# Two heads' attention scores issued in turn on TensorE, with a new order of the attention stage

## The chip, the cores and the metric

The kernel runs on the 8 cores of one Trainium2 chip. Every core runs the same program and computes the output of its own 128 of the 1024 token rows; the cores exchange nothing. A core has TensorE (PE in the profile; PEld is its weight load), VectorE (DVE), ScalarE (ACT), GpSimd (POOL) and SyncE (SP), which issues the DMAs. The metric is the device time of the slowest core in microseconds, as a median over runs.

## The reference, cut to what matters

One layer of a hybrid block on `x` (1024 x 1024, float32). The mixer has three branches: a state-space mixer of width 256, dilated window attention with 6 heads of 64, and forgetting attention with 6 heads of 64.

```
h = rms_norm(x, g_pre_mix);  proj = h @ w_in
u_ssm, qkv_dsa, qkv_fox, f_logit = split(proj)
y_ssm = s5_mixer(u_ssm, ...)                       # scan over the sequence, gelu, gate
y_dsa = dilated_attention(q * 64**-0.5, k, v)      # 6 heads; three patterns of window and dilation,
                                                   # weighted by the softmax of their log-sum-exps
log_f = log_sigmoid(f_logit + b_f);  cum = cumsum(log_f)
# forgetting attention, 6 heads, causal:
p = softmax(q @ k.T * 64**-0.5 + cum_q - cum_k);  y_fox = p @ v
mixed = [rms_norm(y_ssm) | rms_norm(y_dsa) | rms_norm(y_fox)] * g_mix
x = x + rms_norm(mixed @ w_out, g_post_mix)
gate, up = split(rms_norm(x, g_pre_ffn) @ w_gate_up)
x = x + rms_norm((silu(gate) * up) @ w_down, g_post_ffn)
```

## The kernel before, in words

All large products are in float32 precision made of three products: each operand is split into a high and a low half (`..._hi`, `..._lo`), and `three` (L1448) issues high times high, low times high and high times low into one PSUM accumulation (L1450 to L1452 in the profile). The high half is a copy on ScalarE, the low half a subtraction on VectorE or GpSimd.

**Attention.** The 12 heads are units u = 0 to 11: 0 to 5 dilated (704 keys seen), 6 to 11 forgetting (1024 keys). Two heads make a pair n = 0 to 5. The keys of a pair are one 128-row tensor with channels on partitions: the even head on partitions 0 to 63, the odd one on 64 to 127, and the queries alike. `keys(n, b)` projects half b of the columns of a pair (8 input tiles by three products, 24 in all). Then VectorE scales it into `kf` (`key_evac`), ScalarE makes `k_hi` and GpSimd `k_lo`.

A unit's way through the engines:
- `scores(u)` on TensorE: queries by keys in 64 rows, three products for each half, and for forgetting heads two small mask products (L1635).
- `row_max(u)` on VectorE (L1060): adds the bias (`lnc` for the dilated heads; for the others `fb`, the cumulated gates, brought by DMA) and reduces to the negative maximum `nm`, in place in PSUM.
- `exp_row(u)` on ScalarE (L633): the exponential into `pr`, with its sum.
- `transposed(u)` on TensorE (L1648): 6 or 8 transposes of `pr` into banks 4 and 5.
- `probs_high(u)` on ScalarE and `probs_low(u)` on VectorE: split the transposed rows into `pt`.
- `outputs(u)` on TensorE (L1661): rows by values, into bank 6. `out_copy(u)` on ScalarE copies them to `ot`.
- `turned(u)` on TensorE (L1679, L1680): two small products that turn the output. `head_out(u)` on VectorE divides by the sum.

`pr`, `pt`, `ot` and `kf` exist once, so each step of one head waits for that of the head before.

**Other work among the heads.** `queries(slot_hi, slot_lo)` and `queries_transposed(1)` make the queries of pairs 3 to 5; `values(m, ...)` the values of the forgetting heads. Both take their weights from `slot_raw`, split by `slot_high` (ScalarE), `slot_low` on VectorE (second half of the input tiles) and `slot_low` on GpSimd (first half). `cumulated` on VectorE makes the cumulated gates from which SyncE loads `fb`. `mixed([k])` is the output projection's part of input tile k; its weights are the first panels of a stream of 512 KB panels, each split by `panels_high` and `panels_low`. After the attention come the rest of the projection and the gated feed-forward part, on the same stream.

**What sets the order.** There is no scheduler. Each engine runs its own list, written out by hand in loops over n (PE from L1715, DVE from L1138, ACT from L683, SP from L424), and waits on semaphores. PSUM has 8 banks of 512 columns: in the attention stage 0 and 1 for keys, 2 and 3 for one head's scores, 4 and 5 for transposed rows, 6 for outputs, 7 for turned rows, transposed queries and small products. On SP, `load_bias(0)` waits for six row maxima.

Of the kernel before, what the change touches and what calls it, by code (L numbers as in the profile page):

```python
# [28 lines left out]
NH = 6  # L29
# [78 lines left out]
def block_kernel(nc, x_t, x_own, valid, lnc_dram, gains, ffn_gains, gain_rows, w_u, w_q, w_vd, w_vf, w_k, w_panels,  # L108
# [5 lines left out]
    with ctx:  # L114
# [167 lines left out]
        SCORE_BANK = [2] * (UNITS - 1) + [0]  # L282
        VF_BANK = [(0, 1, 7)[m % 3] for m in range(NT)]
# [19 lines left out]
        def key_psum(n, b):  # L303

            return ps[:, b if n else 7 - b, key_bank(n, b)]
# [118 lines left out]
        def _(sync):  # L424
# [82 lines left out]
        def _(act):  # L507
# [57 lines left out]
            def query_high(n):  # L565
                act.wait_ge(qt_mm, n + 1)
                act.activation(q_hi[:], ps[:, 7, 0:ATT_W].rearrange("p (i n) -> p i n", n=P), ACT.Copy,
                               scale=DH ** -0.5).then_inc(q_high, 1)
# [114 lines left out]
            for n in range(PAIRS):  # L683
                if n == 3:
                    query_high(1)
                if 1 <= n < PAIRS - 1:
                    key_high(n + 1, 0)
                if n == 2:
                    act.wait_ge(s5_dve, S5_DVE["y5_gated"] + 1)
                    squares(SSM, yn[:], junk)  # L690
                if n >= 1:
                    out_copy(2 * n - 2)
                    probs_high(2 * n - 1)
                if n == 1:
                    act.wait_ge(s5_pe, S5_PE["gt_mm"] + 1)
                    act.activation(gt[:], ps[:, 7, SSM_W:2 * SSM_W].rearrange("p (k n) -> p k n", n=P),
                                   ACT.Copy).then_inc(s5_act, 1)
                if n == 2:
                    query_copy(1)
                if n == PAIRS - 1:  # L700
                    panels_high(0, 1)
                if n:
                    exp_row(2 * n)
                if n == PAIRS - 1:
                    panels_high(1, 2)
                if 2 <= n < PAIRS - 2:
                    key_weight_high(n + 2)
                if 1 <= n < PAIRS - 2:
                    key_high(n + 1, 1)
                if n == 1:  # L710
                    act.wait_ge(s5_dve, S5_DVE["glu_sum"] + 1)
                    act.activation(sgl[:], sgl[:], ACT.Exp, scale=-1.0).then_inc(s5_act, 1)
                if n == 2:
                    norm_seed(act, SSM)
                if n >= 1:
                    out_copy(2 * n - 1)
                probs_high(2 * n)
                exp_row(2 * n + 1)
                if n == 0:
                    act.wait_ge(s5_dve, S5_DVE["y5_sum"] + 1)  # L720
                    act.activation(yn[:], yn[:], ACT.Gelu_apprx_tanh).then_inc(s5_act, 1)
                    act.preload_act_table_set("natural_log_exp_and_others")
                if n == 1:

                    act.wait_ge(f_dve, 1)
                    act.activation(fz[:, 1, :], fz[:, 1, :], ACT.Exp).then_inc(f_act, 1)
                    act.wait_ge(f_act, 1)
                    act.activation(fz[:, 1, :], fz[:, 1, :], ACT.Ln, bias=one[0:NH, 0:1]).then_inc(f_act, 1)
# [8 lines left out]
                if n == 3:  # L737
# [3 lines left out]
                    for m in range(NT):  # L741
                        value_high(1, m, VF_BANK[m])
# [1209 lines left out]
```

## Time and profile before

| | |
|---|---|
| Runs, us | 365.62, 367.95, 376.44 |
| Median | 367.95 |
| The profiled execution | 367.39 |
| Its span, slowest core (3); fastest (6) | 365.6; 362.5 |
| TensorE busy | 339.2 us, 93% |
| VectorE busy | 265.3 us, 73% |
| ScalarE busy | 196.1 us, 54% |
| GpSimd busy | 109.1 us, 30% |
| DMA queue of SyncE, share of 16 engines | 51.2% |
| Mean granted clock of TensorE, core 3 | 0.967 |

The profiled execution's time is that of the device from start to end; the span is from the first to the last instruction of the slowest core, 1.8 us less. On core 3 the state-space part fills the time up to about 140 us together with the first projections, attention follows to about 260 us, and the feed-forward part takes the rest.

### The profile page before, as it was taken

How to read it: one execution, taken by the hardware profiler on the slowest of the kernel's cores; microseconds unless marked ns; L12 is line 12 of the kernel's file. 1: busy time of each engine (PE TensorE's matmuls, PEld its weight loads, DVE VectorE, ACT ScalarE, POOL GpSimd, SP SyncE). 2: the span in 40 equal slices, each digit the busy share in tenths (PEclk: the TensorE clock that was granted, in tenths of full speed). 3: DMA queues.
4: the chain of work that ended last, by engine and by line, in shares of the span. 5: the costliest groups of instructions: out<-in, count | busy, mean ns of one | idle time of the engine just before them, and what ended most of it. 6: DMA issues, size and time to landing. Idle time of an engine off the chain costs nothing.

```text
span 365.6 us, 5062 instructions; the slowest of 8 cores (362.5 to 365.6 us)
## 1 busy us (share of the span) xinstructions
PE 339.2 (93%) x1868; PEld 292.2 (80%) x1868; DVE 265.3 (73%) x375; ACT 196.1 (54%) x319; POOL 109.1 (30%) x148
## 2 busy tenths in 40 slices
PE   4699779999988999999999999998899999999993
PEld 4588679999968979887999988786686888888882
DVE  3698797899998538864611124597899989999963
ACT  4796546312016536354511123588888677777742
POOL 5899999990246521073100010000000000000000
PEclk9699998999999699999999999999899999999997
DMA  6995300002504310583100069666999999999701
GB/s 91 346 344 174 116 1 2 2 2 77 213 2 115 117 57 3 175 204 140 60 0 2 0 179 301 268 188 228 294 330 354 332 350 279 335 347 340 251 2 58
DMA packets 18701, 60.98 MB, mean 167 GB/s; under 512 B 2280, under 2 KB 4328, under 8 KB 18676
## 3 DMA queue, kind: packets, MB, share of 16 engines
q1 hardware_dynamic: 18676, 60.66, 51.2%
q8 instruction: 15, 0.25, 0.3%
q14 instruction: 10, 0.08, 0.1%
HBM read 60.10 MB, written 0.55 MB: 166 GB/s over the span
## 4 chain that ended last, share of the span: by engine, by line
PE 67%; DVE 25%; issue 3%; DMA 2%; ACT 2%; SPq 0%; DVEq 0%; ACTq 0%
PE ps L1450 20%; PE ps L1451 18%; PE ps L1452 18%; DVE tm L836 4%; DVE split_a L836 3%; DMA u_raw<-w_u 2%; PE ps L1661 2%; PE ps L1648 2%; DVE zz L983 2%; DVE hs L836 2%; DVE zz L836 1%; DVE split_c L836 1%; DVE slot_lo L836 1%; DVE e L836 1%; ACT slot_hi L657 1%
## 5 line engine op out<-in xcount | busy, mean ns | idle before, releaser
L1299 POOL TENSOR_TENSOR k_lo<-kf,k_hi 128x512 fp32r<-128x512 f32 (+2 forms) x11 | 16.8, 1531 | 85.5 <-ACT k_hi L582 85.5
L1450 PE MATMUL ps<-slot_hi,op_hi 128*128 128x384 f32 (+1 forms) x120 | 41.9, 349 | 0.0
L1451 PE MATMUL ps<-slot_lo,op_hi 128*128 128x384 f32 (+1 forms) x120 | 41.1, 342 | 0.0
L1452 PE MATMUL ps<-slot_hi,op_lo 128*128 128x384 f32 (+1 forms) x120 | 41.0, 342 | 0.0
L1450 PE MATMUL ps<-op_hi,kw_hi 128*128 128x512 f32 (+2 forms) x96 | 36.3, 378 | 1.8 <-DVE kf L836 1.7
L1451 PE MATMUL ps<-op_lo,kw_hi 128*128 128x512 f32 (+2 forms) x96 | 35.2, 367 | 0.0
L1452 PE MATMUL ps<-op_hi,kw_lo 128*128 128x512 f32 (+2 forms) x96 | 35.2, 366 | 0.0
L942 DVE SCALAR_TENSOR_TENSOR vs<-ps,rn,vs 128x384 fp32r<-128x384 f32 x14 | 8.6, 618 | 28.3 <-ACT vs L558 28.1
L582 ACT ACTIVATE k_hi<-kf 128x512 fp32r<-128x512 f32 (+2 forms) x12 | 6.7, 561 | 36.2 <-DVE kf L836 36.1
L836 DVE TENSOR_TENSOR split_a<-panel_raw,split_a 128x1024 fp32r<-128x1024 f32 x21 | 24.9, 1219 | 0.8 <-ACT split_a L681 0.8
L1450 PEld LDWEIGHTS ps<-slot_hi,op_hi 128*128 128x128 f32 x120 | 23.0, 192 | 0.3 <-issue 0.2
L1451 PEld LDWEIGHTS ps<-slot_lo,op_hi 128*128 128x128 f32 x120 | 23.0, 192 | 0.0
L1452 PEld LDWEIGHTS ps<-slot_hi,op_lo 128*128 128x128 f32 x120 | 22.8, 190 | 0.0
L1450 PEld LDWEIGHTS ps<-op_hi,kw_hi 128*128 128x128 f32 x96 | 18.9, 197 | 4.6 <-issue 1.9
L558 ACT ACTIVATE vs<-ps,rn 128x384 fp32r<-128x384 f32 x14 | 8.1, 579 | 26.7 <-PE ps L1452 26.7
L681 ACT ACTIVATE split_a<-panel_raw 128x1024 fp32r<-128x1024 f32 x21 | 21.4, 1054 | 0.0
L1452 PEld LDWEIGHTS ps<-op_hi,kw_lo 128*128 128x128 f32 x96 | 18.8, 196 | 2.5
L1451 PEld LDWEIGHTS ps<-op_lo,kw_hi 128*128 128x128 f32 x96 | 18.9, 197 | 2.1
L836 DVE TENSOR_TENSOR pt<-ps,pt 128x512 fp32r<-128x512 f32 (+1 forms) x24 | 14.3, 620 | 8.0 <-ACT pt L642 7.8
L633 ACT ACTIVATE pr<-ps,nm 128x704 f32<-128x704 f32 (+1 forms) x12 | 11.8, 984 | 13.2 <-DVE nm L1060 13.2
L1450 PE MATMUL ps<-op_hi,uh 128*128 128x512 f32 x32 | 13.9, 433 | 5.1 <-DVE ul L836 5.1
L642 ACT ACTIVATE pt<-ps 128x512 fp32r<-128x512 f32 (+1 forms) x24 | 12.1, 542 | 11.8 <-PE ps L1648 11.5
(337 smaller groups left out, 987.2 us busy)
## 6 DMA issues: line engine op xcount, KB each, us to landing
panel_raw<-w_panels SPq DMA_DIRECT2D x30, 512.0 KB, 9.3
more<-w_panels SPq DMA_DIRECT2D x14, 512.0 KB, 13.9
raw_d<-w_panels SPq DMA_DIRECT2D x14, 512.0 KB, 11.7
xt<-x_t SPq DMA_DIRECT2D x8, 512.0 KB, 9.5
raw_m<-w_panels SPq DMA_DIRECT2D x7, 512.0 KB, 10.9
kw_raw<-w_k SPq DMA_DIRECT2D x6, 512.0 KB, 3.8
fb<-cum_scratch SPq DMA_DIRECT2D x6, 512.0 KB, 7.6
raw_h<-w_panels SPq DMA_DIRECT2D x5, 512.0 KB, 12.7
```

What stands on the lines that cost most here:

```text
L558: act.activation(vs[:, m, :, 0:DH], ps[:, bank, 0:ATT_W].rearrange("p (h d) -> p h d", d=DH), ACT.Copy, scale=rn[:, m:m + 1]).then_inc(v_h ...
L633: act.activation(pr[:, cols], two_banks(SCORE_BANK[u])[:, at], ACT.Exp, scale=-1.0, bias=nm[:, u:u + 1], accum_out=den[:, u:u + 1]).then_i ...
L642: act.activation(pt[:, m, 0, :], two_banks(4).rearrange("p (k n) -> p k n", n=P)[:, m], ACT.Copy).then_inc(pt_high, 1)
L681: act.activation(panel(i)[0], raw(i), ACT.Copy).then_inc(panel_high, 1)
L836: return dve.tensor_tensor(out, a, b, op)
L942: dve.scalar_tensor_tensor(out=vs[:, m, :, DH:2 * DH], in0=ps[:, bank, 0:ATT_W].rearrange("p (h d) -> p h d", d=DH), scalar=rn[:, m:m + 1] ...
L983: return dve.tensor_tensor_scan(out=row, data0=decay[:].rearrange("p j c -> p (j c)"), data1=row, initial=0.0, op0=ALU.mult, op1=ALU.add)
L1299: return pool.tensor_tensor(out, a, b, op)
L1450: pe.matmul(out, w_hi, x_hi, start=first, stop=False)
L1451: pe.matmul(out, w_hi, x_lo, start=False, stop=False)
L1452: return pe.matmul(out, w_lo, x_hi, start=False, stop=last)
L1648: last = pe.transpose(ps[:, 4 + b, tok(m % 4)], pr[:, tok(m)], ident[:])
```

## The change

The scores of pairs 2 to 5 are issued by a new function `pair_scores(n)`: for each half of the keys, each of the three products is issued for the even head (partitions 0 to 63) and then for the odd one (64 to 127). The even head's scores go to banks 2 and 3 as before, the odd head's to banks 0 and 1. So the keys of later pairs go to bank 7 (both halves, one after the other, which is why a key half waits for the evacuation of the one before), the turned rows of heads 2 to 11 to bank 4 (between the low half of the next head's `pt` and the next transposes), the transposed queries to bank 7 in one and bank 3 in the other case, the output projection to banks 7 and 3, and the mixed rows' transposes to banks 7 and 2. The loops over pairs are written out, and the steps of the heads are in a new order. On SyncE the loads of two biases stand ahead of those of the mixing row and of `xo`.

```diff
-        SCORE_BANK = [2] * (UNITS - 1) + [0]
-        VF_BANK = [(0, 1, 7)[m % 3] for m in range(NT)]
+        PAIRED = 2
+        SCORE_BANK = [0 if u % 2 and u >= 2 * PAIRED else 2 for u in range(UNITS)]
+        VF_BANK = [(2, 3, 0)[m % 3] for m in range(NT)]
+        QT_BANK = (7, 3)
+        Z_BANK = (7, 3)
...
-            return ps[:, b if n else 7 - b, key_bank(n, b)]
+            if n == 0:
+                return ps[:, 7 - b, key_bank(n, b)]
+            return ps[:, b if (n, b) < (PAIRED + 1, 1) else 7, key_bank(n, b)]
+
+        def turned_psum(u):
+
+            return ps[:, 7 if u < 2 * PAIRED - 2 else 4, 0:DH]
...
-            sync.dma_start(mix_row[:], gain_rows[0].partition_broadcast(P)).then_inc(mix_in, 16)
-            sync.dma_start(xo[:], x_own).then_inc(tail_rows_in, 16)
             load_bias(1)
             sync.wait_ge(max_done, NH)
             load_bias(0)
+            sync.dma_start(mix_row[:], gain_rows[0].partition_broadcast(P)).then_inc(mix_in, 16)
+            sync.dma_start(xo[:], x_own).then_inc(tail_rows_in, 16)
...
+            def pair_scores(n):
+
+                pe.wait_ge(q_split, n // 3 + 1)
+                pe.wait_ge(exp_done, 2 * n)
+                if n == PAIRED:
+                    pe.wait_ge(k_evac, 2 * n + 3)
+                if n == PAIRS - 2:
+                    pe.wait_ge(v_split, DIL_TILES + NT)
+                for b in range(2):
+                    pe.wait_ge(k_low, 2 * n + b + 1)
+                    causal = n >= PAIRS // 2 and b == 1
+                    cols = key_cols(n, b)
+                    rows_ = [slice(DH * s, DH * (s + 1)) for s in range(2)]
+                    out = [ps[:, SCORE_BANK[2 * n + s] + b, key_bank(n, b)] for s in range(2)]
+                    for i, (q_part, k_part) in enumerate(((q_hi, k_hi), (q_hi, k_lo), (q_lo, k_hi))):
+                        for s in range(2):
+                            last = pe.matmul(out[s], q_part[rows_[s], n % 3, :], k_part[rows_[s], n % 2, cols], start=i == 0,
+                                             stop=i == 2 and not causal)
+                    if causal:
+                        for s in range(2):
+                            for m in range(2):
+                                last = pe.matmul(ps[:, SCORE_BANK[2 * n + s] + b, HALF - (2 - m) * P:HALF - (1 - m) * P],
+                                                 ident_b[:], mask_b[:], start=False, stop=m == 1)
+                last.then_inc(qk_done, 2)
...
+            pair_scores(2)
+            turned(2)
+            outputs(3)
+            keys(3, 1, range(KT // 2))
+            transposed(4)
+            keys(3, 1, range(KT // 2, KT))
+            turned(3)
+            outputs(4)
+            queries_transposed(1)
+            transposed(5)
+            keys(4, 0, range(KT // 2))
+
+            pair_scores(3)
+            keys(4, 0, range(KT // 2, KT))
+            turned(4)
+            outputs(5)
+            transposed(6)
+            keys(4, 1)
+            turned(5)
...
+            for m in range(NT):
...
+                values(m, VF_BANK[m], slice(0, ATT_W))
+            keys(5, 0, range(KT // 2))
+            outputs(6)
+            transposed(7)
+
+            pair_scores(4)
...
+            pair_scores(5)
+            turned(8)
+            outputs(9)
+            transposed(10)
+            pe.transpose(ps[:, 2, 0:P], ya[:, tok(2)], ident[:]).then_inc(mix_mm, 1)
+            pe.wait_ge(mix_split, 1)
             mixed([0])
-            outputs(UNITS - 2)
-            transposed(UNITS - 1)
-            turned(UNITS - 2)
+            turned(9)
+            outputs(10)
+            transposed(11)
             mixed([1])
-            outputs(UNITS - 1)
+            turned(10)
+            outputs(11)
```

How it moves instructions is shown at three places; line numbers of the changed kernel differ from those before by 9 on ScalarE, by 25 on VectorE and by 41 and more on TensorE.

TensorE at the scores of pair 2, before:

```order
L1450 MATMUL ps<-k_hi,q_hi 128x448 [waits k_low,exp_done,q_split]
L1451 MATMUL ps<-k_lo,q_hi 128x448
L1452 MATMUL ps<-k_hi,q_lo 128x448
L1450 MATMUL ps<-k_hi,q_hi 128x256 [waits k_low]
L1451 MATMUL ps<-k_lo,q_hi 128x256
L1452 MATMUL ps<-k_hi,q_lo 128x256
```

and after:

```order
L1675 MATMUL ps<-k_hi,q_hi 128x448 [waits k_evac,k_low,exp_done,q_split]
L1675 MATMUL ps<-k_hi,q_hi 128x448
L1675 MATMUL ps<-k_lo,q_hi 128x448 x2
L1675 MATMUL ps<-k_hi,q_lo 128x448 x2
L1675 MATMUL ps<-k_hi,q_hi 128x256 [waits k_low]
L1675 MATMUL ps<-k_hi,q_hi 128x256
L1675 MATMUL ps<-k_lo,q_hi 128x256 x2
L1675 MATMUL ps<-k_hi,q_lo 128x256 x2
L1743 MATMUL ps<-ident,ot 128x64 [waits pt_low,y_done,ot_done]
L1744 MATMUL ps<-ident,ot 128x64
```

The six products of head 4 became twelve, of heads 4 and 5 in turn; the turned rows of head 2 follow at once, where a whole block of keys stood before.

ScalarE around the high half of the values' weights (`slot_hi`), before, with the exponentials of head 5 (704 columns) ahead of it:

```order
L642 ACTIVATE pt<-ps 128x4x128 [waits pt_mm]
L633 ACTIVATE pr,den<-ps,nm 128x704 [waits pt_mm,max_done]
L657 ACTIVATE slot_hi<-slot_raw 128x4x384 [waits slot_in]
L657 ACTIVATE slot_hi<-slot_raw 128x4x384
L567 ACTIVATE q_hi<-ps 128x384 [waits qt_mm]
L582 ACTIVATE k_hi<-kf 128x512 [waits qk_done,k_evac]
```

and after, with the exponentials of heads 6 and 7 (1024 columns) ahead of it:

```order
L642 ACTIVATE pr,den<-ps,nm 128x1024 [waits pt_mm,max_done]
L591 ACTIVATE k_hi<-kf 128x512 [waits qk_done,k_evac]
L658 ACTIVATE ot<-ps 128x256 [waits yt_mm,pv_done]
L651 ACTIVATE pt<-ps 128x4x128 [waits pt_mm,pv_done]
L651 ACTIVATE pt<-ps 128x4x128 [waits pt_mm]
L642 ACTIVATE pr,den<-ps,nm 128x1024 [waits pt_mm,max_done]
L666 ACTIVATE slot_hi<-slot_raw 128x4x384 [waits slot_in]
L666 ACTIVATE slot_hi<-slot_raw 128x4x384
L591 ACTIVATE k_hi<-kf 128x512 [waits qk_done,k_evac]
```

The split moved behind two more heads' exponentials and the copies of head 6.

VectorE after, from row maximum 6 on (1024 columns); `rden` and `ya` are `head_out(4)` and then `head_out(5)`:

```order
L1085 ISA ps,nm<-ps,fb 128x1024 [waits fb_in0,qk_done]
L1085 ISA nm 128x1
L1096 RECIPROCAL rden<-den 128x1 [waits exp_done]
L1100 TENSOR_SCALAR ya<-ps,rden 128x64 [waits yt_mm,dve_chain]
L1085 ISA ps,nm<-ps,fb 128x1024 [waits fb_in1,qk_done]
L1085 ISA nm 128x1
L861 TENSOR_TENSOR kf<-ps,rb 128x512 [waits k_low,k_mm]
L861 TENSOR_TENSOR pt<-ps,pt 128x4x128 [waits pt_high] x2
L861 TENSOR_TENSOR slot_lo<-slot_raw,slot_hi 128x4x384 [waits w_high]
L861 TENSOR_TENSOR kf<-ps,rb 128x512 [waits k_low,k_mm]
L1096 RECIPROCAL rden<-den 128x1 [waits exp_done]
L1100 TENSOR_SCALAR ya<-ps,rden 128x64 [waits yt_mm,dve_chain]
```

Before, the key evacuation `kf` stood directly behind row maximum 6, and the low half `slot_lo` ahead of it, behind `head_out(3)`.

## Rows read from the trace of the kernel before

**Rows 1.** Waits of TensorE, core 3, 140 to 260 us: us in total, times, longest.

```profile
PE ps L1450 <- DVE split_a L836: 2.2, 2, 1.7
PE ps L1450 <- DVE q_lo L949: 0.6, 1, 0.6
PE ps L1774 <- DVE kf L836: 0.3, 1, 0.3
```

**Rows 2.** Windows, core 3: length, busy PE PEld DVE ACT POOL, PEclk, DMA, GB/s.

```profile
237.00:258.00 21.00, 18.79 (x110) 15.74 (x109) 17.95 (x34) 17.86 (x31) 0.00 (x0) 1.00 0.67 214
282.00:360.00 78.00, 77.43 (x344) 62.55 (x344) 66.95 (x73) 54.90 (x71) 0.00 (x0) 1.00 0.80 268
```

**Rows 3.** Timeline of TensorE, core 3: start, duration in us, engine, line, operation.

```profile
146.63 0.46 PE L1450 MATMUL ps<-k_hi,q_hi 64*128 64x448 f32 x1
...
147.78 0.50 PE L1450 MATMUL ps<-op_hi,kw_hi 128*128 128x512 f32 x1
...
153.48 0.33 PE L1679 MATMUL ps<-ident,ot 128*128 128x64 f32 x2
...
154.74 0.47 PE L1450 MATMUL ps<-k_hi,q_hi 64*128 64x448 f32 x1
...
165.38 0.50 PE L1450 MATMUL ps<-k_hi,q_hi 64*128 64x512 f32 x1 [0.59 <-DVE q_lo L949]
...
166.99 0.29 PE L1635 MATMUL ps<-mask_b,ident_b 128*128 128x128 bf16 x2
167.08 0.48 PE L1450 MATMUL ps<-op_hi,kw_hi 128*128 128x512 f32 x1
```

**Rows 4.** The same, state-space part: products of 32 rows by 128 columns.

```profile
77.32 1.43 PE L1588 MATMUL ps<-uo,bbt 32*64 32x128 f32 x64
```

**Rows 5.** Timelines of ScalarE and VectorE, core 3, heads 3 and 4.

```profile
143.91 0.86 ACT L642 ACTIVATE pt<-ps 128x256 fp32r<-128x256 f32 x2
...
153.60 0.19 ACT L633 ACTIVATION_READ_ACCUMULATOR pr<-ps,nm 128x1 f32 x1
...
150.95 1.00 DVE L836 TENSOR_TENSOR pt<-ps,pt 128x256 fp32r<-128x256 f32 x2
```

**Rows 6.** Timelines, core 3: splits of the values' weights, first value product.

```profile
158.14 2.87 ACT L657 ACTIVATE slot_hi<-slot_raw 128x1536 fp32r<-128x1536 f32 x2
...
159.71 3.53 POOL L1299 TENSOR_TENSOR slot_lo<-slot_raw,slot_hi 128x1536 fp32r<-128x1536 f32 x1 [1.27 <-ACT slot_hi L657]
...
161.04 3.82 DVE L836 TENSOR_TENSOR slot_lo<-slot_raw,slot_hi 128x1536 fp32r<-128x1536 f32 x1 [2.51 <-ACT slot_hi L657]
...
118.55 1.74 DVE L836 TENSOR_TENSOR slot_lo<-slot_raw,slot_hi 128x1536 fp32r<-128x1536 f32 x1
...
176.96 0.42 PE L1450 MATMUL ps<-slot_hi,op_hi 128*128 128x384 f32 x1
```

**Rows 7.** Groups by shape, 140 to 240 us: busy, mean ns, idle before.

```profile
L1060 DVE CUSTOM_DVE_ANT_0 ps<-ps,fb 128x1024 f32<-128x1024 f32 x6 | 7.4, 1229 | 6.4 <-PE ps L1635 6.4
L633 ACT ACTIVATE pr<-ps,nm 128x1024 f32<-128x1024 f32 x6 | 6.7, 1120 | 5.8 <-DVE nm L1060 5.8
```

**Rows 8.** Timeline of ScalarE, core 3: key copy and copies of `pt`.

```profile
217.40 0.63 ACT L582 ACTIVATE k_hi<-kf 128x512 fp32r<-128x512 f32 x1 [5.73 <-DVE kf L836]
...
218.20 1.08 ACT L642 ACTIVATE pt<-ps 128x512 fp32r<-128x512 f32 x2
```

**Rows 9.** Windows of core 0, columns as in rows 2.

```profile
100.00:104.00 4.00, 0.40 (x2) 0.02 (x1) 3.93 (x5) 1.36 (x2) 1.15 (x1) 0.92 0.00 0
104.00:110.00 6.00, 5.91 (x26) 5.68 (x27) 5.75 (x5) 0.58 (x1) 3.39 (x3) 0.50 0.00 0
```

**Rows 10.** Windows of core 1, columns as in rows 2.

```profile
102.00:105.00 3.00, 0.44 (x3) 0.21 (x2) 2.97 (x4) 1.36 (x2) 1.45 (x2) 1.00 0.00 0
106.00:109.00 3.00, 3.00 (x16) 3.00 (x15) 3.00 (x1) 0.00 (x0) 2.05 (x1) 0.50 0.00 0
```

**Rows 11.** DMA issues, 140 to 185 us: KB each, median us to landing.

```profile
fb<-cum_scratch SPq DMA_DIRECT2D x4, 512.0 KB, 6.3
```

More of the change, by code:

```diff
@@ new lines, in _ @@
+            key_high(3, 0)
+            out_copy(2)
+            probs_high(3)
+            act.wait_ge(s5_dve, S5_DVE["y5_gated"] + 1)
+            squares(SSM, yn[:], junk)
+            query_copy(1)
+            out_copy(3)
+            exp_row(4)
+            key_weight_high(4)
+            probs_high(4)
+            exp_row(5)
+            norm_seed(act, SSM)
+            key_high(3, 1)
+            out_copy(4)
+            query_high(1)
+            probs_high(5)
+            exp_row(6)
+            key_high(4, 0)
@@ new lines, in _ @@
+            out_copy(5)
+            probs_high(6)
+            exp_row(7)
+            act.wait_ge(slot_in, 48)
+            slot_high()
+            key_high(4, 1)
+            key_weight_high(5)
+            act.wait_ge(y_done, NH)
+            squares(DSA, ya[:, 0:ATT_W], junk)
+            norm_seed(act, DSA)
+            for m in range(NT):
+                value_high(1, m, VF_BANK[m])
+            out_copy(6)
+            probs_high(7)
+            exp_row(8)
+            key_high(5, 0)
@@ new lines, in _ @@
+            tt(yn[:], yn[:], sgl[:], ALU.mult).then_inc(s5_dve, 1)
+            head_out(1)
+            key_evac(3, 0)
+            probs_low(3)
+            norm_mean(dve, link, SSM, SSM_W)
+            cumulated()
+            row_max(4)
+            head_out(2)
+            row_max(5)
+            probs_low(4)
+            key_evac(3, 1)
+            head_out(3)
+            query_low(1)
+            probs_low(5)
+            row_max(6)
+            head_out(4)
+            row_max(7)
+            key_evac(4, 0)
@@ new lines, in _ @@
+            for m in range(NT):
+                value_low(1, m, VF_BANK[m])
+            probs_low(7)
+            row_max(8)
+            row_max(9)
+            key_evac(5, 0)
+            head_out(6)
+            probs_low(8)
+            head_out(7)
+            key_evac(5, 1)
+            dve.wait_ge(k_high, 2 * PAIRS)
+            tt(k_lo[:, 1, half(1)], kf[:], k_hi[:, 1, half(1)].bitcast(f32), ALU.subtract).then_inc(k_low, 1)
+            mixed_low(0, slice(0, 4), quarters(7))
+            probs_low(9)
@@ L1495, in queries_transposed @@
                 for i in range(3):
[L1496 removed]
+                    last = pe.transpose(ps[:, QT_BANK[n], tok(i)], qt[:, tok(i)], ident[:])
                 last.then_inc(qt_mm, 1)
@@ L1788, in _ @@
-            pe.wait_ge(mix_split, 2)
-            pe.wait_ge(exp_done, UNITS - 1)
+            scores(1)
+            transposed(0)
+            keys(2, 1)
+            outputs(0)
+            transposed(1)
+            pe.wait_ge(s5_act, S5_ACT["gelu_done"] + 1)
+            for k in range(2):
+                last = pe.transpose(ps[:, 7, SSM_W + k * P:SSM_W + (k + 1) * P], yn[:, tok(k)], ident[:])
+            last.then_inc(s5_pe, 1)
+            scores(2)
+            keys(3, 0, range(KT // 2))
@@ new lines, in _ @@
+            pe.wait_ge(s5_act, S5_ACT["gt_done"] + 1)
+            pe.wait_ge(row_in, 32)
+            for k in range(2):
+                last = pe.matmul(ps[:, 7, 0:SSM_W], gt[:, k, :], wg[:, k, :], start=k == 0, stop=k == 1)
+            last.then_inc(s5_pe, 1)
+            turned(0)
+            outputs(1)
+            scores(3)
+            transposed(2)
+            turned(1)
+            keys(3, 0, range(KT // 2, KT))
+            outputs(2)
+            transposed(3)
+            pe.wait_ge(w_split, 5)
@@ new lines, in _ @@
+            transposed(7)
+            pair_scores(4)
+            keys(5, 0, range(KT // 2, KT))
+            turned(6)
+            outputs(7)
+            transposed(8)
+            keys(5, 1, range(KT // 2))
+            turned(7)
+            keys(5, 1, range(KT // 2, KT))
+            outputs(8)
+            pe.wait_ge(att_scaled, 1)
+            pe.wait_ge(s5_dve, S5_DVE["y5_scaled"] + 1)
+            pe.wait_ge(k_evac, 2 * PAIRS)
+            for k in range(4):
+                src = yn[:, tok(k)] if k < 2 else ya[:, tok(k - 2)]
+                last = pe.transpose(ps[:, 7, tok(k)], src, ident[:])
```

323 lines of the change are left out of this document (111 added, 212 removed).

## Prediction, made before the changed kernel ran

> **What bounds the kernel now.** I read the views in the order stages, waits, timelines. From 282 us on TensorE is busy for 77.43 of 78 us [rows 2]: a shift of what comes before it passes on to the end. From 237 to 258 us it has 18.79 of 21 us. In the attention stage between, the list of waits shows how little there is to take: from 140 to 260 us TensorE waited 0.6 us for the low half of the queries, 0.3 us for a key evacuation, and 2.2 us for two panel splits in the tail [rows 1]. So TensorE's own work is the bound from 141 to 237 us, and everything else (row maxima, exponentials, splits) hides behind it. That is what the change touches from both sides: it takes matmul time out, and it moves the work that hid the others.
>
> **The scores in turn.** A head of pair 2 takes TensorE from 146.63 to 147.78, 1.15 us; a head of pairs 3 to 5 takes 165.38 to 167.08, 1.70 us, its two mask products about 0.1 us of it (166.99 to 167.08) [rows 3]. Now the two heads' products alternate between partitions 0 to 63 and 64 to 127 and write two different banks. No row shows 64-row products of two heads side by side. The nearest is the 64 products of 32 rows by 128 columns, in turn on four row groups and into four banks: 1.43 us, 22 ns each [rows 4], while the 24 key products of 512 columns take 5.70 us, 147.78 to 153.48, 0.24 us each [rows 3]. At that 0.46 ns per column, 128 columns one after the other would take 59 ns, so row groups do run together. The bounds are therefore no gain (one after the other) and one head for free. I take the second, as the nearest row shows it: the paired block of pair 2 takes 1.15 us instead of 2.3, those of pairs 3 to 5 take 1.70 plus 0.1 for the second head's masks, 1.8 instead of 3.4. Saved: 1.15 + 3 x 1.6 = 5.95 us. Half as many score blocks also mean four fewer changes between 64-row and 128-row products, at some 0.1 us on each side (the score block of pair 2 follows 1.26 us after the turned rows and outputs before it, 153.48 to 154.74 [rows 3], which is 1.1 us elsewhere): 0.6 us. The waits for the queries and the key evacuation go, 0.9 us [rows 1], and one transpose leaves the stretch, 0.1 us. Plus 0.25 us for the keys of pair 4, which before waited for their weights' low half. In all TensorE's work up to the last scores shrinks by 7.8 us, half before the values, half after.
>
> The Trainium skill's page "TensorEngine Tiling (Array Packing)", section "PSUM Bottleneck", speaks against the change: tiling makes TensorE faster and not the evacuation of PSUM, which may become the bound. By that rule part of the saving is handed back as waits for row maxima and exponentials; without it the whole 7.8 us would stand. The next part finds the places by rows.
>
> **First wait: exponentials of head 4.** Before, scores, a whole key block (5.70 us, 147.78 to 153.48), and the second head's scores lay between the scores of head 4 and its transposes. Now it is the paired block 1.15, turned rows and outputs 1.1 and half a key block 2.85: TensorE is there at 146.63 + 5.1 = 151.75. The exponentials of head 4 end at 153.79 (153.60 + 0.19) [rows 5], behind the cumulated gates on VectorE, which nothing in the change shortens. The squares on which those wait now follow head 3's copies (0.86 us a pair), while VectorE's subtractions of head 3 (1.00 us a pair [rows 5]) move ahead of them: I take 0.3 us later, 154.1. **TensorE waits 2.4 us.**
>
> **Second wait: bank 7.** From 154.1: transposes 0.7, half a block 2.85, turned and outputs 1.1, query transposes 0.25, transposes 0.7, half a block 2.9, paired block 1.8: the scores of pair 3 end at 164.4. VectorE takes row maximum 6 (1.23 us [rows 7]), and then `head_out(4)`, which now stands ahead of row maximum 7 and waits for turned rows that TensorE issues after half a key block, at 167.4. So row maximum 7 starts at about 168.2 and the evacuation of keys (4,0) ends at 170.15. Keys (4,1) use the same bank 7 and wait for it, while TensorE is ready at 169.35: **0.8 us.** They end at 175.9, turned rows at 176.25.
>
> **Third wait: the value weights.** `slot_high` and `slot_low(1)` now stand behind the exponentials of head 7 on ScalarE. That engine sits until 170.15 in the key copy, then needs 1.9 us for key, `ot` and `pt` copies (217.40 to 219.28 [rows 8]) and 1.1 us for the exponentials [rows 7]: `slot_high` starts at 173.1. Before, from its start at 158.14 to the end of VectorE's half of the split at 164.86 it took 6.72 us [rows 6]. So the values start at 179.85 and not at 176.25: **3.6 us.** VectorE's half took 3.82 us here beside GpSimd's 3.53 us, and 1.74 us where GpSimd had not started first [rows 6]; the shorter price would give 2.0 us, the lower bound. The Trainium skill's page "SBUF — State Buffer", section "Who interferes with whom", says that of VectorE with two SBUF inputs and GpSimd the second to issue blocks until the first finishes. By that rule it is GpSimd's end plus 1.74, again 179.85; without it 178.2. The change keeps GpSimd first, so row and rule agree on the longer.
>
> In sum to the values: 3.9 saved, 6.8 lost, 179.85 against 176.96 [rows 6], 2.9 us later. From there to the last scores 3.9 saved and no new wait (each evacuation has a half block of keys or the outputs before it): 1.0 us ahead.
>
> **Tail.** Both heads' row maxima of pair 5 now come after one block. Exponentials 10 end about 2.65 us after it (1.23 and 1.12 [rows 7], and the short reads behind each, 0.19 on ScalarE [rows 5], some 0.3 together); TensorE has turned rows and outputs, 1.5 us: wait 1.15. The first panel's split stands behind two row maxima and `head_out(8)`: 0.55. The low half of `pt` 11 stands behind two panel splits: 0.85. The 0.5 us panel wait of before goes: 2.05 lost. The sum stands at +1.1 us against before, from there on PE-bound: 367.4 + 1.1 = 368.5.
>
> **The clock.** What the waits do to it must be added. On core 0 TensorE is busy for 0.40 us of the 4 from 100 to 104, and runs at 0.50 (1.2 GHz) from 104 to 110 [rows 9]. On core 1 it is busy for 0.44 of 3 us and runs at 0.50 from 106 to 109 [rows 10]. A wait of 1.7 us in the tail [rows 1] has no fall behind it, 237 to 258 us stand at 1.00 [rows 2]. Here 2.4 and 3.6 us are new, with dense matmuls behind each. The shorter fall, 3.2 us at half speed, costs 1.6 us; the longer, 6 us, costs 3.0; none costs 0. I take the short one after both waits, as the gaps are the size of core 1's and core 0's: 3.2 us. **Forecast 368.5 + 3.2 = 371.7 us.**
>
> **Edits without a price.** Biases ahead of the mixing row: the two loads land 6.3 us (median) after issue [rows 11]; issued at about 156.5 they land ahead of 164.4, at worst 0.9 us late. The mixing row itself is first needed after `head_out(5)`, over 15 us later, behind the keys. Turned rows in bank 4 wait for the low half of the next head's `pt`; in the walk above those end 1 to 2 us ahead of the half key block, which is their cover. The other bank numbers move no instruction.
>
> The profiled execution took 367.39 us against a median of 367.95 (365.62 to 376.44); the sum is against the former. About 2%, 7.4 us, is what a measurement of this kernel tells from no change.
>
> **Rivals.**
> - *Clock stays up* (17%). For it: the 1.7 us gap without a fall. Against it: core 1's 2.6. 368.5 us.
> - *The gaps don't open* (5%). All gates are ready when TensorE comes; then 7.8 saved, 2.05 lost in the tail: 361.7. For it only that waits are few now; against it the exponentials at 153.79. Faster by over 2% would need the tail's waits gone as well.
> - *Heads don't overlap* (10%): 5.95 comes back, but 1.15 of it inside the first wait, which falls to 1.3 us and then costs no clock: 371.7 + 4.8 - 1.6 = 374.9. For it: no row has 64-row pairs. Against it: rows 4.
> - *Slower by over 2%: half clock for long* (20%). If each wait is followed by 6 us at 0.50, as on core 0, that is 6.0 instead of 3.2, and the tail's 1.15, 0.55 and 0.85 close together make a third fall of 1.6: 368.5 + 7.6 = 376.1. It decides from 6.8 us of loss on, that is 13.6 us at half clock in all. The slowest of eight cores counts, which speaks for it; that before shows no fall from 130 to 258 us speaks against it.
>
> **Numbers.** The forecast has 48%, its own range 369.5 to 374.5 (VectorE's split free of GpSimd 1.6 less; falls of either length). The range 366.5 to 376.5 leaves out the open gates (5%), the upper part of the long falls (7%) and the edges of others (6%). Faster by 2% (under 360.6): a part of the open gates, 2%. Slower by 2% (over 375.3): 12% of the long falls and 4% of the heads one after the other, 16%. Same: 82%.
>
> **What would show it.** In the profile after: paired score products at about 0.23 us per two, not per one; a wait of TensorE of 2.4 us for ScalarE's exponentials, one of 0.8 us for `kf` and one near 3.6 us for `slot_lo`; the first value product about 33 us after the scores of pair 2; a granted clock of 0.50 behind the first and third. It is wrong if the value weights are split before the keys (4,1) end, or if the clock stays at 1.00 and the end falls under 367.

## The result, and the profile after

The changed kernel took 374.60 us (median of 10 runs) against 368.14 us: a ratio of 1.0192, 95% interval 1.0159 to 1.0224. It is slower by 1.9%; whether by more than 2% the interval leaves open. The forecast was 371.7 us in a range from 366.5 to 376.5, and 369.5 to 374.5 for the forecast itself. On some chips used here most runs, also of the kernel before, had one die at a lowered clock, so the tables below give beside each ratio the median span of the four cores of a die whose clock was not lowered: 363.7 us before, 369.6 us changed.

The profiled execution's spans run from 366.9 (core 4) to 374.0 us (core 2); before they ran from 362.5 to 365.6. The slowest core has thus moved away from the others. Core 4 is read first, since from 90 us to the scores of pair 2 it lost as much to half clock as before the change (5.1 us). Starts of the same instructions on it, in us:

| Stretch of core 4 | before | changed | difference |
|---|---|---|---|
| start to first score product of pair 2 | 143.95 | 145.88 | +1.9 |
| to the first value product | 30.28 | 32.33 | +2.05 |
| to the last value product of `slot_hi` by `op_hi` | 33.41 | 34.96 | +1.55 |
| to the first score product of pair 4 (head 8 before) | 8.04 | 5.25 | -2.8 |
| to the second half of the last scores | 17.55 | 16.26 | -1.3 |
| to the first product of the output projection | 4.56 | 5.28 | +0.7 |
| to its last product with `mx_hi` | 16.90 | 18.79 | +1.9 |
| to the end | 108.1 | 108.15 | 0 |

The waits of TensorE on that core, 125 to 262 us (us in total, times, longest); before the change core 4 had the three waits of [rows 1], at the same lengths, and of those below that for `sgl` (0.6) and two for `xu` (1.1):

```profile
PE ps L1491 <- DVE slot_lo L861: 3.3, 1, 3.3
PE ps L1716 <- ACT pr L642: 2.5, 2, 1.4
PE ps L1491 <- DVE split_a L861: 2.2, 3, 1.7
PE ps L1491 <- DVE kf L861: 2.0, 2, 1.4
PE ps L1743 <- DVE pt L861: 0.8, 1, 0.8
PE ps L1891 <- DVE xu L1288: 0.6, 1, 0.6
PE ps L1743 <- DVE sgl L861: 0.6, 1, 0.6
```

The same waits in the timeline of TensorE (start, duration, instruction, in brackets the idle time before it and what ended it), with the first score products of pairs 2 and 5 and the turned rows that follow each block:

```profile
129.27 0.47 PE L1491 MATMUL ps<-op_hi,kw_hi 128*128 128x512 f32 x1 [1.42 <-DVE kf L861]
...
145.88 0.47 PE L1675 MATMUL ps<-k_hi,q_hi 64*128 64x448 f32 x2
...
147.04 0.43 PE L1743 MATMUL ps<-ident,ot 128*128 128x64 f32 x2
...
152.69 0.87 PE L1716 MATMUL ps<-ident,pr 128*128 128x128 f32 x6 [1.42 <-ACT pr L642]
...
168.66 0.50 PE L1491 MATMUL ps<-op_hi,kw_hi 128*128 128x512 f32 x1 [0.55 <-DVE kf L861]
...
178.21 0.55 PE L1491 MATMUL ps<-slot_hi,op_hi 128*128 128x384 f32 x1 [3.32 <-DVE slot_lo L861]
...
233.88 0.50 PE L1675 MATMUL ps<-k_hi,q_hi 64*128 64x512 f32 x2
...
235.79 0.41 PE L1743 MATMUL ps<-ident,ot 128*128 128x64 f32 x2
...
238.48 1.09 PE L1716 MATMUL ps<-ident,pr 128*128 128x128 f32 x8 [1.06 <-ACT pr L642]
...
246.46 0.41 PE L1743 MATMUL ps<-ident,ot 128*128 128x64 f32 x2 [0.78 <-DVE pt L861]
```

Two heads of pair 2 take 1.16 us (145.88 to 147.04), as one did before [rows 3]; two of pair 5 take 1.91 us (233.88 to 235.79) instead of 3.5. Core 4 before, first product of head 10 and the turned rows behind head 11:

```profile
230.62 0.50 PE L1450 MATMUL ps<-k_hi,q_hi 64*128 64x512 f32 x1
...
234.14 0.39 PE L1679 MATMUL ps<-ident,ot 128*128 128x64 f32 x2
```

The saving is there: the two stretches behind the values are 4.1 us shorter. It is given back in the waits, and one of these stands where nothing was forecast: at 129.27 us, 17 us ahead of the first paired product. It is the first half of the keys of pair 3. Their bank, 0, was last used by the half (2, 0), but the changed `keys` waits for the evacuation of (2, 1), which on VectorE stands behind row maximum 2 and so behind the scores just ahead:

```profile
127.89 0.90 DVE L1085 CUSTOM_DVE_ANT_0 ps<-ps,lnc 128x704 f32<-128x704 f32 x1
...
128.70 0.42 DVE L861 TENSOR_TENSOR kf<-ps,rb 128x256 f32<-128x256 f32 x1
```

The clock. Windows of core 4 around the wait for the value weights (columns as in [rows 2]): behind it the granted clock is 0.60 and 0.55 for 4 us. All eight cores show such a fall there; the values took 1.55 us longer than before the change on six of them, and 2.5 us on cores 0 and 2.

```profile
174.00:178.00 4.00, 0.90 (x7) 0.67 (x5) 3.61 (x1) 0.36 (x1) 4.00 (x2) 1.00 0.02 4
178.00:180.00 2.00, 1.79 (x6) 1.79 (x7) 0.76 (x2) 0.00 (x0) 1.29 (x1) 0.60 0.00 0
180.00:182.00 2.00, 2.00 (x9) 2.00 (x8) 1.37 (x7) 1.88 (x3) 0.22 (x1) 0.55 0.01 4
```

Two more falls hit some cores only. Cores 0 and 2 waited 2.6 and 2.25 us at the key wait and ran at half clock behind it; cores 6 and 7 waited 2.5 us there and kept the full clock. The row is core 2's window; its mean clock is 0.62:

```profile
130.00:138.00 8.00, 5.75 (x17) 4.47 (x16) 2.26 (x5) 2.13 (x6) 1.54 (x2) 0.62 0.02 8
```

And cores 0, 5, 6 and 7 fell between 238 and 248 us. There VectorE waited 0.6 to 1.3 us for the bias of head 10, which no core did before the change. This is core 6's row maximum 10:

```profile
237.31 1.23 DVE L1085 CUSTOM_DVE_ANT_0 ps<-ps,fb 128x1024 f32<-128x1024 f32 x1 [1.25 <-DMA fb<-cum_scratch]
```

### The profile page after: what moved, and what is told of

Same layout as the page of the kernel before. It is cut to its first block, busy times and chain, and to the rows that moved or that the text cites. A ratio compares the mean times of both kernels' runs of the same rounds, so it can differ in the third digit from the quotient of the medians.

```text
span 374.0 us, 5060 instructions; the slowest of 8 cores (366.9 to 374.0 us)
## 1 busy us (share of the span) xinstructions
PE 337.9 (90%) x1868; PEld 290.6 (78%) x1868; DVE 266.9 (71%) x375; ACT 195.5 (52%) x319; POOL 108.4 (29%) x148
## 4 chain that ended last, share of the span: by engine, by line
PE 60%; DVE 28%; issue 4%; ACT 3%; DMA 3%; SPq 0%; POOL 0%; DVEq 0%; ACTq 0%
PE ps L1491 17%; PE ps L1492 16%; PE ps L1493 16%; DVE tm L861 4%; DVE split_a L861 3%; DMA u_raw<-w_u 3%; DVE slot_lo L861 2%; PE ps L1716 2%; DVE hs L861 2%; DVE zz L1008 2%; PE ps L1729 2%; DVE zz L861 1%; PE ps L1675 1%; DVE split_c L861 1%; DVE e L861 1%
## 5 line engine op out<-in xcount | busy, mean ns | idle before, releaser
L1491 PE MATMUL ps<-slot_hi,op_hi 128*128 128x384 f32 (+1 forms) x120 | 43.1, 359 | 3.3 <-DVE slot_lo L861 3.3
L1340 POOL TENSOR_TENSOR k_lo<-kf,k_hi 128x512 fp32r<-128x512 f32 (+2 forms) x11 | 18.3, 1666 | 89.0 <-ACT k_hi L591 89.0
L1492 PE MATMUL ps<-slot_lo,op_hi 128*128 128x384 f32 (+1 forms) x120 | 42.2, 351 | 0.0
L1493 PE MATMUL ps<-slot_hi,op_lo 128*128 128x384 f32 (+1 forms) x120 | 42.0, 350 | 0.0
L1491 PEld LDWEIGHTS ps<-slot_hi,op_hi 128*128 128x128 f32 x120 | 23.8, 199 | 3.8 <-DVE slot_lo L861 3.5
L861 DVE TENSOR_TENSOR split_a<-panel_raw,split_a 128x1024 fp32r<-128x1024 f32 x21 | 24.9, 1219 | 0.8 <-ACT split_a L690 0.8
L1492 PEld LDWEIGHTS ps<-slot_lo,op_hi 128*128 128x128 f32 x120 | 23.8, 199 | 0.0
L1493 PEld LDWEIGHTS ps<-slot_hi,op_lo 128*128 128x128 f32 x120 | 23.7, 198 | 0.0
L1491 PE MATMUL ps<-split_a,h_hi 128*128 128x512 f32 x44 | 17.4, 397 | 0.0
```

Source lines behind the costliest of these rows:

```text
L861: return dve.tensor_tensor(out, a, b, op)
L1340: return pool.tensor_tensor(out, a, b, op)
L1491: pe.matmul(out, w_hi, x_hi, start=first, stop=False)
L1492: pe.matmul(out, w_hi, x_lo, start=False, stop=False)
L1493: return pe.matmul(out, w_lo, x_hi, start=False, stop=last)
```

## The experiments

Theory: the pairing pays as forecast, and named waits with the half clock behind them give it back. Rival: the paired products or the new order as such cost time, and the waits are slack that only moves. The results in one table; ratios to the kernel before, where the runs allowed one:

| Kernel | ratio, 95% interval | span of a die, us |
|---|---|---|
| before | 1 | 363.7 |
| changed | 1.0192 (1.0159 to 1.0224) | 369.6 |
| own_wait | 1.0121 (1.0090 to 1.0151) | 366.75 |
| split_early | 1.0037 (1.0009 to 1.0066) | 364.35 |
| head_by_head | 1.0189 (1.0151 to 1.0228) | 369.9 |
| busy_wait | 1.0187 (1.0155 to 1.0219) | 368.9 |
| both_mended, both_again | none | 361.8, 361.95 |
| before_wait, before_wait_again | none | 366.35, 366.65 |
| head_apart | none | 374.3 |
| best | none | 359.6 |
| biases_early | none | 368.6 |
| best2 | 0.9858 (0.9820 to 0.9896) | 358.45 |

**own_wait**

```diff
                     elif n > PAIRED:
-                        pe.wait_ge(k_evac, 2 * n + b)
+                        pe.wait_ge(k_evac, 2 * n + b - (1 if n == PAIRED + 1 else 0))
```

> The changed kernel with one number altered: the first half of the keys of pair 3 waits for the evacuation of the half that used its own bank (5 evacuations) and not for the next one (6). Theory 'needless wait': in the changed kernel the scores of pair 2 start 1.9 us later on core 4 at the same loss to half clock, and TensorE waits 1.4 us (2.2 to 2.6 us on cores 0 and 2) for this evacuation; without it the scores of pair 2 start at 143.4 to 146.6 us as before the change, cores 0 and 2 have no half clock from 128 to 138 us, and the median falls by 2 to 4 us to about 371 to 372.5. Rival 'the wait only moves': the evacuation's time is taken up by the later wait for the exponentials of head 4 (1.4 us, behind the cumulated gates on VectorE), which grows by what TensorE gains; then the start of the values and the median move by under 0.7 us.

2.9 us came back. The scores of pair 2 start at 142.8 to 146.0 us, before the change at 143.4 to 146.6; no core is at half clock from 128 to 138 us, and the median, 371.76 us, is in the expected range. The stretch from there to the values keeps its length (32.3 us) and the wait for the exponentials its 1.4 us: the gates' chain on VectorE moved ahead with TensorE, so the rival falls. On core 0 the wait for the value weights, 3.31 us, had no half clock behind it, and the values took 33.4 us; on the other seven it had. Core 2 in the window shown above:

```profile
130.00:138.00 8.00, 7.39 (x43) 6.14 (x42) 3.91 (x9) 4.27 (x11) 0.72 (x1) 1.00 0.00 0
```

**before_wait, before_wait_again** put the same wait into the kernel before:

```diff
+                    elif (n, b) == (3, 0):
+                        pe.wait_ge(k_evac, 6)
                     else:
                         pe.wait_ge(k_evac, 2 * (n - 1) + b + 1)
```

> The kernel before the change with one wait altered to that of the changed kernel: the first half of the keys of pair 3 waits for six evacuations and not five. Theory 'needless wait': the scores of pair 2 start 2 us later and 3 us on cores with half clock behind the gap, and as TensorE is busy from there on, this passes to the end: ratio 1.005 to 1.009. Rival 'hidden': the wait is covered by the chain through the gated branch on VectorE, which TensorE meets 12 us later (0.6 us wait at the turned rows), and the ratio is under 1.002.

> Once more the kernel before the change with the wait for six evacuations, for a ratio. In its trace TensorE waited 2.2 to 2.5 us there, and the scores of pair 2 began at 146.1 to 148.8 us instead of 143.4 to 146.6. Theory 'needless wait': ratio 1.005 to 1.009. Rival 'hidden': under 1.002.

Neither gave a ratio, so the expected one is not tested. The span of a die rose by 2.7 to 2.9 us, as much as own_wait took away. TensorE waits there on every core read; this is core 5 of before_wait:

```profile
129.57 0.47 PE L1450 MATMUL ps<-op_hi,kw_hi 128*128 128x512 f32 x1 [2.53 <-DVE kf L836]
```

This core idled 2.53 us and shows no half clock behind it, while core 2 of the changed kernel fell after 2.25 us, and core 2 of before_wait after 1.42 us. How long TensorE idles thus does not settle by itself whether its clock falls.

**split_early**

```diff
             probs_high(5)
+            act.wait_ge(slot_in, 48)
+            slot_high()
...
             exp_row(7)
-            act.wait_ge(slot_in, 48)
-            slot_high()
```

> The changed kernel with the high half of the values' weights split on ScalarE ahead of the exponentials of head 6 (in the 5.4 us in which that engine idles, 159.1 to 164.6 us on core 4) and not behind those of head 7; VectorE's and GpSimd's halves keep their places in their lists. Theory 'late split': the 3.3 us wait for the low half goes, and with it the half clock behind it (1.7 to 2.5 us): the values start about 3.2 us earlier after the scores of pair 2 (29 instead of 32.3 us), take 33.4 instead of 35.0 us, and the median falls by 4.5 to 5.5 us to about 369 to 370. VectorE's half, no longer beside GpSimd's, takes 1.74 and not 3.76 us. Rival 'another wait takes its place': the values' start is then held by the evacuation and low halves of pair 4, and under 2 us is gained.

5.25 us came back, as expected. The values start 28.8 us behind the scores of pair 2 and take 33.4 us, and no core falls there. Core 4, first the changed kernel's splits, then split_early's (its VectorE half is at 1.75 us):

```profile
171.48 2.88 ACT L666 ACTIVATE slot_hi<-slot_raw 128x1536 fp32r<-128x1536 f32 x2
...
173.06 3.48 POOL L1340 TENSOR_TENSOR slot_lo<-slot_raw,slot_hi 128x1536 fp32r<-128x1536 f32 x1 [13.95 <-ACT slot_hi L666]
...
174.39 3.76 DVE L861 TENSOR_TENSOR slot_lo<-slot_raw,slot_hi 128x1536 fp32r<-128x1536 f32 x1 [3.05 <-ACT slot_hi L666]
```

```profile
160.98 2.88 ACT L666 ACTIVATE slot_hi<-slot_raw 128x1536 fp32r<-128x1536 f32 x2
...
162.56 3.51 POOL L1340 TENSOR_TENSOR slot_lo<-slot_raw,slot_hi 128x1536 fp32r<-128x1536 f32 x1 [1.51 <-ACT slot_hi L666]
...
173.22 1.75 DVE L861 TENSOR_TENSOR slot_lo<-slot_raw,slot_hi 128x1536 fp32r<-128x1536 f32 x1
```

VectorE's half ends 1.6 us behind GpSimd's where the two overlap, and takes 1.75 us by itself. The Trainium skill's page "SBUF — State Buffer", section "Who interferes with whom", says that a VectorE instruction with two SBUF inputs contends with a GpSimd one that reads SBUF, and that the one that issues second is blocked. The trace agrees.

**busy_wait**

```diff
             turned(5)
+            keep_busy(12, 2)
             pe.wait_ge(w_split, 6)
```

> The changed kernel with 12 small products of the identity (some 2.9 us, results unused, into bank 2) issued ahead of TensorE's wait for the low half of the values' weights; the wait itself stays. Theory 'the clock falls because TensorE idles': the values start at the same time, no core has a granted clock of 0.50 in the 10 us behind that start, the values take 33.4 and not 35.0 us, and the median falls by 1.5 to 2.5 us. Rival 'the fall has another cause': the 0.50 stretch stays, and the median is unchanged within 0.7 us.

In place, the theory holds: the values start 32.3 us behind the scores, as in the changed kernel, no core is at half clock behind that start, and they take 33.4 us. The same windows of core 4:

```profile
178.00:180.00 2.00, 1.42 (x9) 1.24 (x8) 0.74 (x2) 0.00 (x0) 1.86 (x1) 1.00 0.00 0
180.00:182.00 2.00, 2.00 (x13) 2.00 (x12) 1.86 (x7) 1.31 (x2) 0.00 (x0) 1.00 0.01 4
```

At the end it missed: 1.5 to 2.5 us were expected, the span of a die fell by 0.7 us and the median by 0.6. In its trace four cores fell behind the key wait (130 to 136 us; two in that of the changed kernel) and two in the tail, and the slowest, core 1, had both. Five cores waited for the bias of head 10, up to 3.1 us. What decides which core falls behind the key wait is not settled.

**head_by_head**

```diff
-                    for i, (q_part, k_part) in enumerate(((q_hi, k_hi), (q_hi, k_lo), (q_lo, k_hi))):
-                        for s in range(2):
+                    for s in range(2):
+                        for i, (q_part, k_part) in enumerate(((q_hi, k_hi), (q_hi, k_lo), (q_lo, k_hi))):
```

> The changed kernel with the same twelve products of a pair, but the three of the even head and then the three of the odd head for each half, not in turn. Theory 'heads share the array only in turn': a block of pairs 3 to 5 takes 3.4 and not 1.9 us from its first product to its mask, that of pair 2 2.2 and not 1.16 us; the median rises by about 3 to 5 us (pair 2's share is hidden in the wait for the exponentials of head 4). Rival 'the saving comes from fewer blocks and changes, not from the turn': the blocks take within 0.3 us of what they take now, and the median stays within 1 us.

Nothing changed: pair 2 takes 1.17 us, pair 5 1.91 us, though three products of one head are now issued ahead of three of the other. Core 4, first products and turned rows of pair 2, then the first weight loads:

```profile
145.52 0.48 PE L1675 MATMUL ps<-k_hi,q_hi 64*128 64x448 f32 x2
...
146.69 0.43 PE L1743 MATMUL ps<-ident,ot 128*128 128x64 f32 x2
```

```profile
145.52 0.19 PEld L1675 LDWEIGHTS ps<-k_hi,q_hi 64*128 64x128 f32 x2 [0.25 <-issue]
```

The theory that the turn is needed is wrong. The rival's reason, fewer blocks and changes, is not shown by that either; the next run decides.

**head_apart** issues both halves of the even head, masks included, and then those of the odd head:

```diff
-                for b in range(2):
+                for s in range(2):
+                    rows_ = slice(DH * s, DH * (s + 1))
+                    for b in range(2):
...
+                        for i, (q_part, k_part) in enumerate(((q_hi, k_hi), (q_hi, k_lo), (q_lo, k_hi))):
```

> The changed kernel with all products of the even head (both key halves, and in pairs 3 to 5 its two mask products of 128 rows) ahead of those of the odd head. The kernel with three and three took as long as the one in turn, so the turn itself is not what lets the heads share TensorE. Theory 'neighbours are enough, a product of 128 rows parts them': pair 2, which has no masks, still takes 1.2 to 1.4 us for both heads; pairs 3 to 5, where the masks stand between, take 3.2 to 3.5 us instead of 1.9; the median rises by 3 to 5 us, to a ratio of 1.027 to 1.033. Rival 'only a few products are looked ahead': with six in a row pair 2 takes 1.7 to 2.3 us as well.

Timeline of core 4, pair 2 and then the start of each head, the masks and the next keys at pair 3:

```profile
147.52 0.46 PE L1674 MATMUL ps<-k_hi,q_hi 64*128 64x448 f32 x1
147.83 0.35 PE L1674 MATMUL ps<-k_lo,q_hi 64*128 64x448 f32 x1
148.03 0.36 PE L1674 MATMUL ps<-k_hi,q_lo 64*128 64x448 f32 x1
148.03 0.47 PE L1674 MATMUL ps<-k_hi,q_hi 64*128 64x448 f32 x2
...
149.18 0.43 PE L1741 MATMUL ps<-ident,ot 128*128 128x64 f32 x2
```

```profile
162.82 0.50 PE L1674 MATMUL ps<-k_hi,q_hi 64*128 64x512 f32 x1
...
164.42 0.28 PE L1678 MATMUL ps<-mask_b,ident_b 128*128 128x128 bf16 x2
164.64 0.50 PE L1674 MATMUL ps<-k_hi,q_hi 64*128 64x512 f32 x1
...
166.30 0.48 PE L1491 MATMUL ps<-op_hi,kw_hi 128*128 128x512 f32 x1
```

Behind the masks the second head starts alone, and the pair takes 3.5 us. Pair 2 takes 1.66 us: the odd head's first product, seventh in the list, starts at 148.03 us together with the even head's third, not with its first. So the heads do run side by side, within a few products and not across one of 128 rows; that part of the theory held, its 1.2 to 1.4 us for pair 2 did not, and the rival's 1.7 to 2.3 us lies nearer. From pair 4's first product to the second half of the last scores, a stretch without waits, TensorE takes 19.8 us instead of 16.3: the gain is that of two heads at a time, not of fewer blocks. The span of a die rose by 4.7 us, though not by this alone: the values took 35.9 to 36.2 us, with a longer half clock, and no core waited for the bias. The median was 378.6 us.

**both_mended, both_again** are own_wait and split_early in one.

> The changed kernel with both edits together: the keys of pair 3 wait for their own bank alone, and the high half of the values' weights is split ahead of the exponentials of head 6. Singly they brought the ratio from 1.0192 to 1.0121 and 1.0037. Theory 'two separate gaps': the gains add up, ratio 0.9966 (0.994 to 0.999), scores of pair 2 start at 143.4 to 146.6 us, values 28.8 us later, no core at half clock from 128 to 138 or from 174 to 188 us. Rival 'one budget of idle time': taking away one gap opens another, and the two together give 1.001 or more.

> Once more the changed kernel with the two edits together (own bank's wait, early split), for a ratio: its three undisturbed runs took 365.4 to 368.5 us. Theory 'two separate gaps': the sum of the single gains, ratio 0.9966 (0.994 to 0.999). Rival 'one budget of idle time': 1.001 or more.

The span of a die fell by 7.7 us, the single gains add up to 8.1. That makes them two gaps. Neither gave a ratio, so the expected one is not tested.

**best** adds three edits to these two: `keys(3, 1, range(KT - 2))` ahead of `transposed(4)`, and

```diff
             row_max(6)
-            head_out(4)
             row_max(7)
+            head_out(4)
...
             head_out(8)
-            row_max(11)
             panels_low(0, 1)
+            row_max(11)
...
-            panels_low(1, 3)
+            panels_low(1, 2)
             probs_low(UNITS - 1)
+            panels_low(2, 3)
```

> Both edits, and three more for the other waits that the trace of the changed kernel shows: six of the eight input tiles of the keys (3,1) ahead of the transposes of head 4 instead of four (wait of 1.4 us for its exponentials); row maximum 7 ahead of head 4's output on VectorE (wait of 0.55 us for bank 7); in the tail the first panel's low half ahead of row maximum 11 and the third's behind the low half of head 11 (waits of 0.45 and 0.8 us). Theory 'named waits add up': 1.4 + 0.55 + 1.0 = 3.0 us less than both edits alone, ratio 0.986 to 0.991. Rival 'they are slack': exponentials and panels are then met a little later, under 1 us is gained, ratio 0.994 or more.

The span of a die fell by another 2.3 us, not the 3.0 of the named waits: the values now start 27.1 instead of 28.8 us behind the scores, but seven of eight cores waited 0.4 to 2.9 us for the bias of head 10, since all ahead of it came earlier. The expected ratio is not tested.

**biases_early** is the changed kernel with

```diff
-            for i in range(10):
+            for i in range(3):
                 sync.dma_start(raw(i), w_panels[i]).then_inc(arrival(i), 16)
             load_bias(4)
             load_bias(5)
+            for i in range(3, 10):
+                sync.dma_start(raw(i), w_panels[i]).then_inc(arrival(i), 16)
```

> The changed kernel with the loads of the biases of heads 10 and 11 issued on SyncE behind three panels of the output projection and not behind ten. In the changed kernel VectorE waits 0.6 to 1.3 us for that bias ahead of row maximum 10 on cores 0, 5, 6 and 7, and those four alone run at half clock from 238 to 248 us. Theory 'the bias is late behind the panels': no core waits for it, the last scores are followed by the first mixed product after 5.3 us on all cores (now 5.3 to 6.3), no core is at half clock from 238 to 250 us, the mean span falls by about 1.3 us and the slowest core's by 1 to 2.5 us (ratio 1.013 to 1.017 against 1.0192). Rival 'the panels are the bound': they are then late instead, TensorE's waits for panel splits grow by over 1 us, and the ratio stays above 1.018.

No core waits for the bias, the first mixed product follows the last scores by 5.3 us on all eight cores, and none is at half clock from 238 to 250 us. Core 6, changed kernel and this one:

```profile
238.00:248.00 10.00, 7.91 (x41) 6.47 (x41) 7.69 (x15) 7.83 (x14) 0.00 (x0) 0.83 0.43 131
```

```profile
238.00:248.00 10.00, 7.80 (x50) 6.25 (x48) 8.85 (x17) 8.63 (x15) 0.00 (x0) 1.00 0.97 346
```

The span of a die fell by 1.0 us, near the 1.3 expected; the expected ratio is not tested.

**best2** is best with biases_early.

> The five edits of before (own bank's wait, early split, six input tiles ahead of the transposes of head 4, row maximum 7 ahead of head 4's output, two panel splits moved in the tail) and the biases of heads 10 and 11 behind three panels. In the trace without the last edit seven of eight cores waited 0.4 to 2.9 us for the bias, and five of them ran at half clock behind it. Theory 'named waits add up': another 1.5 to 3 us, a median of 361.5 to 363.5 us, ratio 0.982 to 0.988 against the kernel before. Rival 'it is all spent': over 364.5 us, as the exponentials of head 10 and the panels bind in its place.

It beats both kernels: 363.76 us, ratio 0.9858 with its interval from 0.9820 to 0.9896. The time is just above the 361.5 to 363.5 us that were named, the ratio within the range; 1.15 us of span came from the last edit, under the 1.5 to 3 expected. How much of this the kernel before would gain from the same edits in its tail was not run.

## Why the prediction was right, and where not

- **TensorE's saving.** 1.15 us for pair 2 and 1.8 for the others; measured 1.16, and 1.80 (pair 4) to 1.91. The bound that it took, one head for free, was the right choice, and [rows 4] the right witness; that the heads alternate was not needed. All in all TensorE's work shrank by 3.25 us ahead of the values (5.3 us of waits, but a stretch only 2.05 us longer) and by 4.1 behind, against 3.9 and 3.9. The rival nearest to the measured time, heads that don't overlap (374.9), falls by the 1.16 us.
- **The place ahead of the scores of pair 2.** This step failed. The prediction let everything up to 146.63 us stand and said that the bank numbers move no instruction. The diff has the condition in plain sight, `2 * n + b` for `2 * (n - 1) + b + 1`, which is one more for the half (3, 0). It cost 2.9 us of span (own_wait).
- **First wait**, 2.4 us: measured 1.42. The exponentials of head 4 ended 0.7 us earlier behind the scores than taken, since row maximum 4 now follows the gates directly. Mechanism right, size off.
- **Second wait**, 0.8: measured 0.55. **Third**, 3.6: measured 3.32. The lower bound, 2.0, was indeed wrong here, as GpSimd ran first.
- **Tail**, 1.15, 0.55 and 0.85 us: measured 1.06, 0.45 (0.27 and 0.18) and 0.78. The two stretches of the tail cost 2.6 us more on core 4 (0.7 and 1.9), against 2.05; the named waits make 1.8 of it, and the other 0.8 is no wait in the list. The late bias, 0.6 to 1.3 us on four cores, is missing from the prediction; its text treats two other biases alone. A transfer that was hidden before had lost its cover: the panels and the bias are issued when the values are done, and row maximum 10 follows the last value product by 22.7 us on core 4, before the change by 24.9.
- **The clock.** 3.2 us were forecast behind the first and the third wait. None fell behind the first; behind the third all did (1.55 us on six cores, 2.5 on two). The rest came behind the key wait and the late bias, on some cores.
- **PSUM evacuation.** The Trainium skill's page "TensorEngine Tiling (Array Packing)", section "PSUM Bottleneck", says that tiling speeds up TensorE but not the evacuation of PSUM. The trace agrees where the exponentials are waited for, 1.42 and 1.06 us. The longest wait, 3.3 us, is for a split of weights, and the key wait stands ahead of any paired product.
- **The sum.** 371.7 against 374.6 us, inside the wide range and just outside the narrow one. Of the 2.9 us, 0.75 is the base (367.39, where the median was 368.14), and 0.6 the slowest core, whose median rose by 6.5 us where the span of a die rose by 5.9. The other 1.6 is these 5.9 against the 4.3 of the sum, and there errors of both signs meet. The forecast had no key wait (2.9) and no late bias (1.0), put the tail 0.55 too low and the saving 0.45 too high; that is 4.9 us too little. It put the three waits ahead of the values 1.5 too high (1.0, 0.25 and 0.3), and the half clock behind the first of them, 1.6, did not come; that is 3.1 too much. So the errors cancel for the most part, and that the sum came so near is luck.

## What to carry to other kernels

Compare every semaphore threshold of a changed wait with the buffer that it protects, also far from the change; one count too many costs as much as the change may bring. When steps move forward, look for DMAs whose issue order stays as it was: the transfer that was early is late for a reader that comes sooner. Two 64-row products of different halves share TensorE when they are near each other in its list and no 128-row product stands between.

## What the runs showed of the hardware

Products on partitions 0 to 63 and on 64 to 127 need not alternate: three of one side issued ahead of three of the other took the same 1.17 us for pair 2, against 1.15 us for one head alone, and its weight loads show both heads' first at 145.52 us; a product thus started three places ahead of its turn. With six ahead of six the seventh started with the third, four places ahead, and the block took 1.66 us. Half clock (1.2 GHz) behind the wait for the values' weights went on all eight cores when 12 small products stood in the wait. Waits of 2.53 us (before_wait, core 5) and 3.31 us (own_wait, core 0) were passed at full clock; waits of 2.25 us (changed kernel, core 2) and 1.42 us (before_wait, core 2) were followed by half clock.
